# Norm vectors requested by SyncE, and the order of two tiles behind GLA and RWKV

**Profiler page.** The page is one execution under the profiler, slowest core; times in us unless marked ns, Lnnn a source line. Parts: engine busy times, 40 slices in busy tenths (PEclk is TensorE's granted clock), DMA queues, the critical chain, the costliest instruction groups (busy, mean ns, idle before and its releaser), DMA issues.

```text
span 3141.9 us, 43722 instructions
## 1 busy us (share of the span) xinstructions
PE 2968.6 (94%) x17464; PEld 2568.8 (82%) x17464; DVE 1928.5 (61%) x2374; ACT 1430.7 (46%) x1829; POOL 33.5 (1%) x19
## 2 busy tenths in 40 slices
PE   7998999999899999888889999998999999989998
PEld 6887888888788888777776887887788888988887
DVE  5666666666666666665555666667666665655665
ACT  4445445445444544642222445445545444444443
POOL 0000000000000000000000000000000000000000
PEclk9999999999999999989999999999999999999999
DMA  8643565654465563420003565643565666553662
GB/s 239 206 129 114 180 188 160 194 160 138 141 187 169 179 202 108 149 91 1 1 1 102 170 185 173 196 143 115 178 189 150 193 184 164 179 157 108 196 194 85
DMA packets 614845, 471.23 MB, mean 150 GB/s; under 512 B 40545, under 2 KB 572385, under 8 KB 614708
## 3 DMA queue, kind: packets, MB, share of 16 engines
q1 hardware_dynamic: 610196, 460.73, 48.7%
q10 hardware_dynamic: 4512, 8.58, 0.8%
HBM read 466.37 MB, written 1.84 MB: 149 GB/s over the span
## 4 chain that ended last, share of the span: by engine, by line
PE 80%; DVE 11%; ACT 5%; issue 2%; SPq 1%; DMA 0%; PEldq 0%; DVEq 0%; PEld 0%; ACTq 0%
PE pair_bank L404 26%; PE pair_bank L405 13%; PE pair_bank L563 11%; PE out_banks L417 6%; PE out_banks L419 6%; PE out_banks L418 6%; PE out_banks L563 2%; DVE low L339 2%; ACT high L329 1%; DVE mix L2214 1%; PE pair_bank L2055 1%; PE pair_bank L2068 1%; DVE h L698 1%; PE pair_bank L2066 1%; DVE mix L2215 1%
## 5 line engine op out<-in xcount | busy, mean ns | idle before, releaser
L339 DVE TENSOR_TENSOR low<-raw,high 128x3072 fp32r<-128x3072 f32 (+2 forms) x326 | 931.7, 2858 | 742.2 <-ACT high L329 739.5
L404 PE MATMUL pair_bank<-x_parts,high 128*128 128x512 f32 x3520 | 1239.1, 394 | 18.2 <-DVE x_parts L746 15.8
L405 PE MATMUL pair_bank<-x_parts,low 128*128 128x256 f32 x3520 | 985.3, 280 | 0.0
L329 ACT ACTIVATE high<-raw 128x3072 fp32r<-128x3072 f32 (+2 forms) x326 | 771.5, 2366 | 296.6 <-PE out_banks L419 193.4
L404 PEld LDWEIGHTS pair_bank<-x_parts,high 128*128 128x128 f32 x3520 | 660.7, 188 | 174.5 <-issue 16.4
L405 PEld LDWEIGHTS pair_bank<-x_parts,low 128*128 128x128 f32 x3520 | 665.7, 189 | 9.4
L444 ACT ACTIVATE sq_scratch<-pair_bank 128x512 f32<-128x512 f32 x220 | 131.7, 599 | 582.7 <-PE pair_bank L405 582.7
L417 PE MATMUL out_banks<-high,hid_h 128*128 128x512 f32 x880 | 348.2, 396 | 4.0 <-DVE hid_l L480 4.0
L419 PE MATMUL out_banks<-high,hid_l 128*128 128x512 f32 x880 | 347.8, 395 | 0.0
L418 PE MATMUL out_banks<-low,hid_h 128*128 128x512 f32 x880 | 347.7, 395 | 0.0
L563 PE MATMUL pair_bank<-high,x_parts 128*128 128x256 f32 x1216 | 233.5, 290 | 6.1 <-DVE low L339 2.9
(11 more groups left out here) (348 smaller groups left out, 3119.8 us busy)
## 6 DMA issues: line engine op xcount, KB each, us to landing
raw<-in_ffn_w_in_dram SPq DMA_DIRECT2D x352, 512.0 KB
raw<-in_ffn_w_out_dram SPq DMA_DIRECT2D x176, 512.0 KB
raw<-in_ffn_w_dram SPq DMA_DIRECT2D x132, 512.0 KB
raw<-in_w_in_dram SPq DMA_DIRECT2D x32, 1024.0 KB
raw<-in_gla_w_in_dram SPq DMA_DIRECT2D x12, 1024.0 KB
raw<-in_rwkv_w_rkv_dram SPq DMA_DIRECT2D x12, 1024.0 KB
raw<-in_swa_w_qkv_dram SPq DMA_DIRECT2D x10, 1024.0 KB
raw<-in_swa_w_o_dram SPq DMA_DIRECT2D x8, 1024.0 KB
```

The lines of the kernel that those rows point to most:

```text
L329: nc.scalar.activation(high[u % SPLIT][:, lo:w], raw[u % RAW][:, lo:w], ACT.Copy).then_inc(high_ready, count)
L339: nc.vector.tensor_tensor(low[u % SPLIT][:, lo:w], raw[u % RAW][:, lo:w], high[u % SPLIT][:, lo:w].bitcast(F32), ALU.subtract).then_inc(we ...
L404: nc.tensor.matmul(o, H[:, w], x_parts[:, k, :], start=(k == 0), stop=False)
L405: last = nc.tensor.matmul(o[:, 0:SEQ], L[:, w], xh[:, k, :], start=False, stop=(k == KB - 1))
```

**Starting point.**

| what | value |
|---|---|
| time, median of 3 runs | 3153.58 us (3142.14 to 3155.13) |
| profiled execution: its own time | 3143.74 us |
| profiled execution: span | 3141.9 us |
| TensorE matmuls busy | 2968.6 us (94%) |
| VectorE busy | 1928.5 us (61%) |
| ScalarE busy | 1430.7 us (46%) |
| chain of waits, share of TensorE / VectorE / ScalarE | 80% / 11% / 5% |
| mean granted clock of TensorE | 0.981 |
| DMA, mean | 150 GB/s |

**Computes.**

```python
def rmsnorm(x, g, eps=NORM_EPS):
    xf = x.astype(jnp.float32)
    y = xf * lax.rsqrt(jnp.mean(xf * xf, axis=-1, keepdims=True) + eps)
    return (y * g.astype(jnp.float32)).astype(x.dtype)

def swiglu(x, w_in, w_out):
    gate, up = jnp.split(x @ w_in, 2, axis=-1)
    return (jax.nn.silu(gate) * up) @ w_out

for layer in range(DEPTH):
    g = norm_g[layer]
    ff = swiglu(rmsnorm(h, g[0]), ffn_w_in[layer, 0], ffn_w_out[layer, 0])
    h = h + 0.5 * rmsnorm(ff, g[1])
    u = rmsnorm(h, g[2])
    ...                                   # m = the layer's mixer of u
    h = h + rmsnorm(m, g[3])
    ff = swiglu(rmsnorm(h, g[4]), ffn_w_in[layer, 1], ffn_w_out[layer, 1])
    h = h + 0.5 * rmsnorm(ff, g[5])
```

**Patch.** For the crossings behind the first block, the vectors are requested by SyncE in the block ahead of the crossing: in an FFN before its last five units, in a mixer right behind the last unit of its output projection. ScalarE requests only those of the first crossing. In the two crossings behind GLA and RWKV, where a projection without bias ends the block, VectorE multiplies and adds tile 0 once its root is there, and then multiplies tile 1 once the root of tile 1 is there; ScalarE takes the squares of tile 1 as soon as the last product is done.

```diff
--- before.py
+++ after.py
@@ -260,6 +260,9 @@
         def tile_early(st):
             return st.kind == "cross" and st.turn and st.at > 0 and ends_in_tiles(stages[st.at - 1])
 
+        def first_tile_early(st):
+            return tile_early(st) and stages[st.at - 1].kind == "proj"
+
         def tile_wait(eng, st, t):
 
             if not tile_early(st):
@@ -504,6 +507,7 @@
                     load_unit(sp, st.u0 + q, ffn_parts(st, q, i * (UNROLL * P) + q * P, i * (UNROLL * P) + (q - 1) * P), i)
             for dst, src in st.loads:
                 sp.dma_start(dst(mix), src, allow_slow_non_contiguous=True).then_inc(consts_loaded, 16)
+            load_gains(sp, stages[st.at + 1])
             for q in range(2 + LOOPS * UNROLL, FB + 1):
                 load_unit(sp, st.u0 + q, ffn_parts(st, q, q * P, (q - 1) * P))
 
@@ -602,6 +606,8 @@
                 u = st.u0 + c
                 slot = raw[u % RAW][:, 0:chunk.kb * chunk.n].rearrange("p (k n) -> p k n", k=chunk.kb)
                 load_unit(sp, u, [(slot[:, :, at:at + src.shape[2]], src) for at, src in chunk.parts])
+                if st.dest == "out" and c == len(st.chunks) - 1:
+                    load_gains(sp, stages[st.at + 1])
                 if st.beside_sp is not None:
                     st.beside_sp(env, sp, st, c)
 
@@ -624,13 +630,13 @@
             ins.then_inc(act_link, 1)
             act.wait_ge(act_link, act_links[0])
 
-        def load_gains(act, st):
+        def load_gains(eng, st):
             if st.post_gained:
-                act.dma_start(gain[0][:, :], spread(st.post.gain)).then_inc(gain_loaded[0], 16)
+                eng.dma_start(gain[0][:, :], spread(st.post.gain)).then_inc(gain_loaded[0], 16)
             if st.turn:
-                act.dma_start(gain_columns[st.turned0 % 2][:, :], st.pre.columns).then_inc(columns_loaded[st.turned0 % 2], 16)
+                eng.dma_start(gain_columns[st.turned0 % 2][:, :], st.pre.columns).then_inc(columns_loaded[st.turned0 % 2], 16)
             elif st.pre is not None:
-                act.dma_start(gain[1][:, :], spread(st.pre.gain)).then_inc(gain_loaded[1], 16)
+                eng.dma_start(gain[1][:, :], spread(st.pre.gain)).then_inc(gain_loaded[1], 16)
 
         def squares_of(act, src, total, at=0):
 
@@ -651,7 +657,7 @@
                         root_of(act, t, 1 / post.scale, ln_eps[:, int(1 / post.scale) - 1:int(1 / post.scale)])
                     else:
                         tile_wait(act, st, t)
-                        if t == 1:
+                        if t == 1 and not first_tile_early(st):
                             tiles_gained[0] += 1
                             act.wait_ge(tile_gained, tiles_gained[0])
                         link_act(act, squares_of(act, out_banks[:, t * D:(t + 1) * D], squares[:, t:t + 1]))
@@ -724,11 +730,19 @@
                         dve.wait_ge(root_ready, roots + t + 1)
                         link(dve, v_.tensor_tensor(y[:, t, :], y[:, t, :], gain[0][:, :], ALU.mult))
                 else:
-                    tile_wait(dve, st, 1)
-                    gained_tile(1).then_inc(tile_gained, 1)
-                    dve.wait_ge(root_ready, roots + 1)
-                    link(dve, gained_tile(0))
-            residual(0)
+                    if first_tile_early(st):
+                        dve.wait_ge(root_ready, roots + 1)
+                        link(dve, gained_tile(0))
+                        residual(0)
+                        dve.wait_ge(root_ready, roots + 2)
+                        link(dve, gained_tile(1))
+                    else:
+                        tile_wait(dve, st, 1)
+                        gained_tile(1).then_inc(tile_gained, 1)
+                        dve.wait_ge(root_ready, roots + 1)
+                        link(dve, gained_tile(0))
+            if not (st.post_gained and post.bias is None and first_tile_early(st)):
+                residual(0)
             if pre is None or st.turn:
                 residual(1)
                 if st.turn:
@@ -966,8 +980,6 @@
             act.wait_ge(h_loaded, 16)
             n_loads = 0
             for s, st in enumerate(stages):
-                if s and stages[s - 1].kind == "cross" and stages[s - 1] is not crossings[-1]:
-                    load_gains(act, crossings[crossings.index(stages[s - 1]) + 1])
                 for dst, src in st.loads if st.kind != "ffn" else []:
                     if dst == "halves":
                         dst = lambda mix: sq_scratch[:, 0:7 * P].rearrange("p (n s) -> p n s", n=7)
```

**Effect.** The kernel needs nearly the same time, 0.25% less.

| | before | after |
|---|---|---|
| time, median of 22 executions each | 3144.95 us (3141.04 to 3155.13) | 3140.25 us (3130.21 to 3143.19) |
| ratio of the times, 95% interval | | 0.9975 [0.9967, 0.9984] |
| span of the profiled execution | 3141.9 us | 3138.3 us |
| mean granted clock of TensorE in it | 0.981 | 0.981 |
| TensorE matmuls busy | 2968.6 us | 2967.6 us |

The ratio is 7.9 us of 3145 (5.0 to 10.4 us), the medians differ by 4.7 us, the two traced spans by 3.6 us. The three executions of before that were known ahead of the prediction had a median of 3153.58; with 19 more it was 3144.95.

A forecast was written before the change was run, and what follows sets the result against it. The prediction took TensorE, busy for 94% of the span, as the bound. It took 2.0 us for tile order and 0.8 us for requests, about 3 us, off 3153.6 us and predicted 3150 us, range 3139 to 3158 us.

The forecast's parts named there:

- The order of the tiles: Crossings behind GLA and RWKV: working tile 0 before tile 1 saves 0.9 to 1.1 us each, about 2 us for both.
- The forecast for h: RWKV crossing: tile 1 multiplied and added from 1724.75 to 1727.45, so its h is done 1.1 us earlier than before.
- The matmuls that keep TensorE warm: RWKV crossing: they end at 1729.07 and hold back the turning of tile 0 a little, leaving 0.9 to 1.1 us.
- The requests where RWKV begins: RWKV's start: ScalarE's first shift work stood 0.87 us behind its first issue; moving the issues to SyncE counted as 0.8 us.
- The other 14 starts: In front of the FFNs and other projections: ScalarE's issues fall under the first unit's matmuls, so moving them counts as nothing.
- The feared late weights: Norm vectors queued ahead of the next block's weights delay those at some crossings; 1.5 us at ten of 15 gives 3166 us.
- 2.0 + 0.8, about 3 us: Whole kernel: 2.0 us from tile order at two crossings plus 0.8 us at RWKV's start, taken off 3153.6 us.
- a TensorE that stops only at the crossings: Whole kernel: TensorE is the bound, busy 94% of the span, stopping only where ScalarE and VectorE hand over the norms.

**Why the prediction was right about the mechanism and wrong about the size.**

**The order of the tiles: right, at 0.87 and 0.92 us for the forecast 0.9 to 1.1.** The prediction worked out, event by event, that VectorE could do tile 0 while TensorE finished tile 1, and that the squares of tile 1 would no longer stand behind VectorE. In the trace after, those squares start 0.07 us ahead of the warming matmuls instead of 1.32 behind them, and tile 1's h is complete 0.87 us sooner. The forecast for h was 1.1. The missing 0.2 is the 0.20 us that VectorE idled between the end of its weight split and its first multiplication: its chain of two multiplications and two additions is what sets the end now, and the forecast let it begin at once. The matmuls that keep TensorE warm hold back the turning of tile 0, as forecast, but TensorE then still idled 0.27 us for tile 1, so they cost nothing of the gain. With this order alone the kernel took 3144.5 us, ratio 0.9983 [0.9971, 0.9994].

**The requests where RWKV begins: right, 0.85 for the forecast 0.8 us.** The forecast took the time from ScalarE's first request there to its first work as what it would gain. ScalarE's idle time ahead of that work fell from 2.14 to 1.29 us, and TensorE's behind it from 7.32 to 6.47. Putting this pair of requests back into the changed kernel brought the 0.85 back, and splitting it into four made it 2.0.

**The other 14 starts: nothing was forecast, and 13 gave nothing.** The prediction let ScalarE's issues lie there under the first unit's matmuls. Outside the stretches at half rate the two traces show a step at one of them, 0.29 us where GLA begins; it is in all five traces with those requests on SyncE and in none of the six with them on ScalarE. ScalarE issued those requests only after the work that now begins earlier, so what brings this step stays open. With all requests moved and the old tile order the kernel took 3146.5 us, ratio 0.9996 [0.9983, 1.0009]. The feared late weights did not come: TensorE began no block later than before, and the norm vectors landed in 5.7 to 6.9 us from SyncE.

**The sum: the step that failed.** "2.0 + 0.8, about 3 us" holds for the order of work, which the traces put at 2.9. It was then taken for the whole difference, 3.6 us with the rounding to 3150, and the measured ratio is 7.9 us (5.0 to 10.4). The sum had no term for TensorE's clock, though the page before showed a mean of 0.981 and the three times before differed by 13 us. It also started from a TensorE that stops only at the crossings, but in a window of 462 us in RWKV TensorE was busy for 403 us at a granted clock of 0.93, and the time at half rate in RWKV changed from one execution to the next. Over 148 executions of nine groups of runs, a straight line with one slope gives 2.2 us for 0.001 of mean granted clock; the distance of two groups along it is their difference at the same clock. The 34 executions of the changed kernel had a mean of 0.9809 and the 56 of before 0.9801: about 1.8 us of the mean difference of 6.3 us between them, in these larger groups. A second group of 21 executions of before, in a series of its own, came out 3.1 us faster on average than the first group of 35, with nothing changed but a mean clock of 0.9808 for 0.9797. These two groups of one kernel lie 0.0011 apart in clock, the changed kernel and before 0.0008, so a part of the 7.9 us can be which clocks the executions happened to get.

In RWKV alone four traces of the kernel before had 68.3, 71.7, 71.7 and 75.1 us at half rate. The Trainium skill, "TensorE: Matmul & The Clock Gate", Part 1, What's actually happening, says that the watching of activity is free-running and doesn't start with the kernel, so that the same kernel has different counts of matmuls at the low clock by the phase at its start. The traces agree in that the time at the low clock differs between executions; that the phase is why, no run here shows. The same page, under Terms, puts the penalty for time at half rate (K/N = 4/8) at half of that time. Here the executions show less: 0.001 of mean clock is 6.3 us at half rate in 3140 us, and cost 2.2 us, 0.35 us for each. Most of this kernel's half-rate time lies inside the mixers (68.3 of some 120 us in RWKV alone), where TensorE also waits for other engines, which would fit, but no run took the two apart.

**What caused the measured outcome.** The main cause that is shown is the order of the tiles behind GLA and RWKV: 1.8 us by two shorter waits. Shown too: 0.85 us by ScalarE's two requests at RWKV's start, and 0.29 us where GLA begins, by moving the requests, in a way that is not known; 2.9 us in all. Of the 6.3 us between all executions of the two kernels that leaves 3.4. About 1.8 us go with a mean clock higher by 0.0008, by the line through all executions; whether the change has a part in that, or chance, wasn't settled. Open: 1.6 us by which the changed kernel is faster than its four steps at the same mean clock. The first comparison, with 22 executions of each kernel, had 7.9 us in place of these 6.3.

Two explanations were tried and didn't hold: a gain by freed ScalarE at all 15 starts (0.1 us with the requests alone at the same clock, steps at two starts only), and that less idle time of TensorE where RWKV begins cuts its half-rate time (64.9 us in both traces of the changed kernel, but 81.9 us in the kernel before with that one idle time cut). That an execution with the old tile order can fall to half rate at those crossings was seen in no trace, but no trace with that order had a mean clock below 0.979, where 18 of 79 executions with the old order and 1 of 69 with the new one lay. This count, and RWKV itself, which lasted 458.1 and 458.2 us in the two traces of the changed kernel and 461.1 to 464.2 us in the four of before, are the best pointers that are left.

**The time itself.** 3150 was set from 3153.58, the median of three executions, which was 8.6 us above that of 22. The measured 3140.25 lay inside the range of 3139 to 3158 near its lower end, held by the range's width and not by its centre.

**What to carry to other kernels.**

At a point where two engines hand the halves of a result to each other, work the early half in the order in which it comes, even if the late half has the longer chain behind it: the time was there while TensorE finished the other half. Move a request off an engine's queue only where that engine's next work is waited for: of the requests at 15 starts those at one were worth 0.85 us, those at another 0.29, and the rest nothing. When a change is worth less than the scatter of the kernel, read its steps from two traces laid on each other, instruction by instruction, and ahead of any forecast give the clock a term of its own.

**What the runs showed of the hardware that was not expected.**

An issue on ScalarE's queue took 0.33 to 0.64 us of that engine's time, and four in a row put the next work back by 2.0 us. The Trainium skill, "DMA: Bandwidth & Descriptors", Issuing engines are not separate DMA queues, says that transfers share the same 16 DMA engines whichever engine starts them, and that starting them from several engines saves only the starting time. The runs agree where RWKV begins: the two requests took 0.34 and 0.46 us of ScalarE's time, and moving them gained 0.85. Landing itself took 6.0 us in the median from SyncE, in the midst of its weights, and 4.3 from ScalarE, and no crossing waited for either. The 0.29 us where GLA begins are not such starting time.

How long TensorE runs at half rate in one execution can be worth more than the whole change: the kernel before with only RWKV's two requests moved waited 0.86 us less where RWKV begins, and its RWKV still lasted 466.9 us against 461.1, with 81.9 us at half rate against 68.3.

Executions of one kernel on one core spread over 16 us (3139.25 to 3155.62) with the mean granted clock between 0.976 and 0.983, and two groups of them taken in different series differed by 3.1 us on average.
